# Attention probabilities scaled by GpSimd between pooling steps, then transposed by TensorE

**Profile.** The page is one execution under the profiler, slowest core; times in us unless marked ns, Lnnn a source line. Parts: engine busy times, 40 slices in busy tenths (PEclk is TensorE's granted clock), DMA queues, the critical chain, the costliest instruction groups (busy, mean ns, idle before and its releaser), DMA issues. The chain is left out here.

```text
span 2434.6 us, 36006 instructions
## 1 busy us (share of the span) xinstructions
PE 2227.7 (92%) x12721; PEld 1709.7 (70%) x12722; DVE 1597.5 (66%) x1935; ACT 1252.1 (51%) x1430; POOL 464.9 (19%) x494
## 2 busy tenths in 40 slices
PE   6989999989999917999999999999999999999958
PEld 4757887766788715777777777777777777777732
DVE  4486225559534325888767777677888878888826
ACT  3265223326423204676656556566677766666632
POOL 0030000042000030322222122212323222222210
PEclk9999999898999957999999999999999999999978
DMA  7200333520133244999878878787999988899648
GB/s 230 78 14 24 99 100 109 176 76 1 31 105 103 87 140 141 360 351 338 290 286 291 293 278 312 262 313 290 337 352 360 356 295 319 307 332 335 237 182 330
DMA packets 224714, 542.85 MB, mean 223 GB/s; under 512 B 28630, under 2 KB 101503, under 8 KB 224586
## 3 DMA queue, kind: packets, MB, share of 16 engines
q1 hardware_dynamic: 201338, 488.71, 56.9%
q0 software_dynamic: 21728, 48.50, 5.5%
q10 hardware_dynamic: 1584, 4.79, 0.5%
HBM read 510.97 MB, written 35.81 MB: 225 GB/s over the span
## 5 line engine op out<-in xcount | busy, mean ns | idle before, releaser
L1252 DVE TENSOR_TENSOR w_lo_e<-raw_e,w_hi_e 128x2048 fp32r<-128x2048 f32 x384 | 877.9, 2291 | 233.3 <-ACT w_hi_e L1128 232.9
L1128 ACT ACTIVATE w_hi_e<-raw_e 128x2048 fp32r<-128x2048 f32 x384 | 734.5, 1914 | 147.5 <-PE banks L1371 135.0
L1366 PE MATMUL banks<-w_hi_e,x_hi 128*128 128x512 f32 x1024 | 333.9, 407 | 14.1 <-issue 9.6
L1366 PE MATMUL banks<-w_hi_e,x_lo 128*128 128x512 f32 x1024 | 323.1, 397 | 0.0
L1371 PE MATMUL banks<-w_lo_e,x_hi 128*128 128x512 f32 x1024 | 280.8, 396 | 0.0
L435 DVE TENSOR_TENSOR w_lo_m<-raw_m,w_hi_m 128x2048 fp32r<-128x2048 f32 (+2 forms) x56 | 118.2, 2111 | 205.1 <-ACT w_hi_m L430 204.7
L1366 PEld LDWEIGHTS banks<-w_hi_e,x_hi 128*128 128x128 f32 x1024 | 184.5, 190 | 62.2 <-issue 22.4
L1366 PEld LDWEIGHTS banks<-w_hi_e,x_lo 128*128 128x128 f32 x1024 | 194.0, 189 | 45.5
L1371 PEld LDWEIGHTS banks<-w_lo_e,x_hi 128*128 128x128 f32 x1024 | 193.5, 189 | 45.5
L567 PE MATMUL banks<-h_hi,w_hi_m 128*128 128x512 f32 x496 | 203.1, 409 | 14.8 <-DMA bias_rows<-in_pool_scale 10.7
L569 PE MATMUL banks<-h_hi,w_lo_m 128*128 128x512 f32 x496 | 193.9, 391 | 0.0
(11 more groups left out here) (256 smaller groups left out, 3306.1 us busy)
## 6 DMA issues: line engine op xcount, KB each, us to landing
raw_e<-in_w_up SPq DMA_DIRECT2D x256, 1024.0 KB, 10.7
raw_e<-in_w_down SPq DMA_DIRECT2D x128, 1024.0 KB, 10.9
raw_m<-in_w_in SPq DMA_DIRECT2D x34, 512.0 KB, 5.2
ys<-y_rows SPq DMA_DIRECT2D x32, 512.0 KB, 10.1
raw_m<-in_w_in SPq DMA_DIRECT2D x12, 1024.0 KB, 6.5
xs<-in_x SPq DMA_DIRECT2D x16, 512.0 KB, 6.0
raw_m<-in_w_attn_br SPq DMA_DIRECT2D x16, 512.0 KB, 4.1
raw_m<-in_w_out SPq DMA_DIRECT2D x8, 1024.0 KB, 5.0
```

What stands on the lines that cost most here:

```text
L1128: nc.scalar.activation(w_hi[:, h, :], raw[:, r, :], ACT.Copy).then_inc(hi_done, 1)
L1252: nc.vector.tensor_tensor(w_lo[:, h, :], raw[:, r, :], w_hi[:, h, :].bitcast(F32), ALU.subtract).then_inc(lo_done, 1)
L1366: nc.tensor.matmul(ps[:, bank + c, :], m[:, 2 * s + i, :], whi[:, i, 512 * c:512 * c + 512], start=s == 0 and i == 0 and which == 0, stop= ...
```

**Starting point.**

| | before |
|---|---|
| time, median of 3 | 2436.0 us (2435.38 to 2436.95) |
| profiled execution: its own time, its span | 2436.25 us, 2434.6 us |
| busy: TensorE, VectorE, ScalarE, GpSimd | 92%, 66%, 51%, 19% |
| attention of the first half: first score read (L924) of unit 1, of unit 8, of unit 32 | at 126.53, 149.26, 204.70 us |
| last output copy (L946) of the first half | at 212.53 us |
| GpSimd's pooling in the first half: 22 steps | 123.22 to 148.27 us; with one copy 23.6 us busy |
| pooling in the second half | 539.27 to 564.30 us |

**Reference program.**

```python
    scores = jnp.where(valid[None, :, None, None], scores, NEG_INF)
    sink = jnp.broadcast_to(sinks.astype(jnp.float32).reshape(1, 1, N_KV_HEADS, GROUP, 1, 1),
                            scores.shape[:-1] + (1,))
    probs = jax.nn.softmax(jnp.concatenate([scores, sink], axis=-1), axis=-1)[..., :-1]
    out = jnp.einsum('bnhgqk,bnkhd->bnqhgd', probs.astype(v.dtype), vb)
...
    for g, w in enumerate(POOL_WINDOWS):
        sl = slice(g * POOL_GROUP_WIDTH, (g + 1) * POOL_GROUP_WIDTH)
        c = cs0[:, :, sl]
        lower = jnp.pad(c, ((0, 0), (w - 1, 0), (0, 0)))[:, :S]
        total = c[:, 1:] - lower
        count = jnp.minimum(jnp.arange(1, S + 1), w).astype(jnp.float32)[None, :, None]
        outs.append(total / count - uf[:, :, sl])
```

**Patch.** ScalarE computes the exponential of the sink itself, one small activation for each of the two heads, in place of one on a difference that VectorE made; the subtraction is gone. The diagonals are gone: VectorE ends a unit's work at the reciprocal, and GpSimd multiplies the unit's 128x512 probabilities by it in place. TensorE then transposes them with the identity. GpSimd does one scaling for each unit and one pooling step behind each, until the 22 steps are used up. The reciprocal has two buffers and waits for the scaling of the unit two before.

```diff
--- before.py
+++ after.py
@@ -252,11 +252,8 @@
     wide = gate[:].rearrange("p a n -> p (a n)")
     win = [wide[:, 0:HIST + HALF], wide[:, HIST + HALF:2 * (HIST + HALF)]]
 
-    diag = [wide[:, 2 * (HIST + HALF) + 2 * P * i:][:, 0:2 * P] for i in range(3)]
-
     sumsq, rms, rstd = sb("sumsq", [P, TT]), sb("rms", [P, TT]), sb("rstd", [P, TT])
-    smax, negmax = sb("smax", [P, 2, 2]), sb("negmax", [P, 2, 2])
-    sdiff, sexp = sb("sdiff", [P, 2, 2]), sb("sexp", [P, 2, 2])
+    smax, negmax, sexp = sb("smax", [P, 2, 2]), sb("negmax", [P, 2, 2]), sb("sexp", [P, 2, 2])
     psum_row, den, rden = sb("prob_sum", [P, 2, 2]), sb("den", [P, 2, 2]), sb("rden", [P, 2, 2])
     logits = sb("logits", [P, TT, E])
     top, top_i, top_f = sb("top", [P, TT, 8]), sb("top_i", [P, TT, 8], U32), sb("top_f", [P, TT, TOPK])
@@ -294,7 +291,7 @@
     v_ready = sem("v_ready")
     rope_ready, rope_done = sem("rope_ready"), sem("rope_done")
     scored, max_done, exp_done = sem("scored"), sem("max_done"), sem("exp_done")
-    diag_done, pt_ready, pt_evac = sem("diag_done"), sem("pt_ready"), sem("pt_evac")
+    scaled, inverted, pt_ready, pt_evac = sem("scaled"), sem("inverted"), sem("pt_ready"), sem("pt_evac")
     pv_ready, o_evac = sem("pv_ready"), sem("o_evac")
     mix_ready, mix_hi, mix_evac = sem("mix_ready"), sem("mix_hi"), sem("mix_evac")
     q_hi_done, q_lo_done = sem("q_hi_done"), sem("q_lo_done")
@@ -507,7 +504,10 @@
                         nc.scalar.activation(probs[:, n % 4, 256 * hh:256 * hh + 256], scores[:, b, 256 * hh:256 * hh + 256],
                                              ACT.Exp, bias=negmax[:, b, hh:hh + 1], scale=HD ** -0.5,
                                              accum_out=psum_row[:, b, hh:hh + 1])
-                    nc.scalar.activation(sexp[:, b, :], sdiff[:, b, :], ACT.Exp, scale=HD ** -0.5).then_inc(exp_done, 1)
+                    for hh in range(2):
+                        head = 2 * (n % (HEADS // 2)) + hh
+                        ins = nc.scalar.activation(sexp[:, b, hh:hh + 1], sinks[:, head:head + 1], ACT.Exp, bias=negmax[:, b, hh:hh + 1])
+                    ins.then_inc(exp_done, 1)
                 if n >= 3:
                     m = n - 3
                     act.wait_ge(pt_ready, hf * UNITS + m + 1)
@@ -642,15 +642,14 @@
                     ins.then_inc(scored, 1)
                 if 3 <= n < UNITS + 3:
                     m = n - 3
-                    pe.wait_ge(diag_done, hf * UNITS + m + 1)
+                    pe.wait_ge(scaled, hf * UNITS + m + 1)
                     if m >= 2:
                         pe.wait_ge(pt_evac, hf * UNITS + m - 1)
                     for kk in range(2):
                         for hh in range(2):
                             c = P * (2 * kk + hh)
-                            ins = nc.tensor.matmul(ps[:, (6, 2)[m % 2], c:c + P],
-                                                   probs[:, m % 4, 256 * hh + P * kk:256 * hh + P * kk + P],
-                                                   diag[m % 3][:, P * hh:P * hh + P], start=True, stop=True)
+                            ins = nc.tensor.transpose(ps[:, (6, 2)[m % 2], c:c + P],
+                                                      probs[:, m % 4, 256 * hh + P * kk:256 * hh + P * kk + P], ident[:])
                     ins.then_inc(pt_ready, 1)
                 if n >= 4:
                     m = n - 4
@@ -756,17 +755,28 @@
             pool.wait_ge(proj_evac, hf * NPE + NPE)
             pool.wait_ge(rope_done, hf * len(ROPED) + len(ROPED))
             pool.wait_ge(merged_done, hf * KT)
-            for g, w in enumerate(POOL_WINDOWS):
-                src, n = u[:, g, :], 1
-                i = 0
-                while n < w:
-                    lo = 2 * n - 1
-                    st.link(nc.gpsimd.tensor_tensor(win[i % 2][:, lo:], src[:, lo:], src[:, lo - n:HIST + HALF - n], ALU.add))
-                    src, n, i = win[i % 2], 2 * n, i + 1
-                st.link(nc.gpsimd.tensor_scalar(pooled[:, g, :], src[:, HIST:], 1.0 / w, None, ALU.mult))
-                st.link(nc.gpsimd.tensor_tensor(pooled[:, g, 0:HIST], pooled[:, g, 0:HIST],
-                                                fix[:, bass.ds(hf, 1), HIST * g:HIST * g + HIST].rearrange("p a n -> p (a n)"), ALU.mult))
-                st.link(nc.gpsimd.tensor_tensor(pooled[:, g, :], pooled[:, g, :], u[:, g, HIST:], ALU.subtract))
+
+            def pooling():
+
+                for g, w in enumerate(POOL_WINDOWS):
+                    src, n = u[:, g, :], 1
+                    i = 0
+                    while n < w:
+                        lo = 2 * n - 1
+                        yield st.link(nc.gpsimd.tensor_tensor(win[i % 2][:, lo:], src[:, lo:], src[:, lo - n:HIST + HALF - n], ALU.add))
+                        src, n, i = win[i % 2], 2 * n, i + 1
+                    yield st.link(nc.gpsimd.tensor_scalar(pooled[:, g, :], src[:, HIST:], 1.0 / w, None, ALU.mult))
+                    yield st.link(nc.gpsimd.tensor_tensor(pooled[:, g, 0:HIST], pooled[:, g, 0:HIST],
+                                                          fix[:, bass.ds(hf, 1), HIST * g:HIST * g + HIST].rearrange("p a n -> p (a n)"), ALU.mult))
+                    yield st.link(nc.gpsimd.tensor_tensor(pooled[:, g, :], pooled[:, g, :], u[:, g, HIST:], ALU.subtract))
+
+            steps = pooling()
+            for m in range(UNITS):
+                pair = probs[:, m % 4, :].rearrange("p (h n) -> p h n", h=2)
+                pool.wait_ge(inverted, hf * UNITS + m + 1)
+                nc.gpsimd.tensor_tensor(pair, pair, rden[:, m % 2, :].unsqueeze(2).to_broadcast([P, 2, 2 * P]), ALU.mult).then_inc(scaled, 1)
+                next(steps, None)
+            assert next(steps, None) is None
             nc.gpsimd.tensor_copy(u[:, :, 0:HIST], u[:, :, HALF:HALF + HIST]).then_inc(hist_done, 1)
             assert st.n == MIX_POOL_STEPS, st.n
             x2_half = x2_dram.rearrange("(h t p) n -> h t p n", p=P, t=TT)
@@ -926,19 +936,15 @@
                     st.link(ins)
                     snk = sinks8[:, 2 * p:2 * p + 2]
                     st.link(nc.vector.tensor_tensor(smax[:, b, :], smax[:, b, :], snk, ALU.max))
-                    nc.vector.tensor_scalar(negmax[:, b, :], smax[:, b, :], -(HD ** -0.5), None, ALU.mult)
-                    nc.vector.tensor_tensor(sdiff[:, b, :], snk, smax[:, b, :], ALU.subtract).then_inc(max_done, 1)
+                    nc.vector.tensor_scalar(negmax[:, b, :], smax[:, b, :], -(HD ** -0.5), None, ALU.mult).then_inc(max_done, 1)
                 if 1 <= n <= UNITS:
                     m = n - 1
                     b = m % 2
                     dve.wait_ge(exp_done, hf * UNITS + m + 1)
                     st.link(nc.vector.tensor_tensor(den[:, b, :], psum_row[:, b, :], sexp[:, b, :], ALU.add))
-                    st.link(nc.vector.reciprocal(rden[:, b, :], den[:, b, :]))
-                    if m >= 3:
-                        dve.wait_ge(pt_ready, hf * UNITS + m - 2)
-                    for hh in range(2):
-                        ins = nc.vector.tensor_scalar(diag[m % 3][:, P * hh:P * hh + P], ident[:], rden[:, b, hh:hh + 1], None, ALU.mult)
-                    ins.then_inc(diag_done, 1)
+                    if m >= 2:
+                        dve.wait_ge(scaled, hf * UNITS + m - 1)
+                    nc.vector.reciprocal(rden[:, b, :], den[:, b, :]).then_inc(inverted, 1)
                 if n >= 4:
                     m = n - 4
                     blk, p = divmod(m, HEADS // 2)
```

**Estimate beforehand.** GpSimd's work in all 32 units, with VectorE waiting on it, was to bound each half: 22 units at 2.75 us plus ten at 2.0, 80.5 against 78.2, plus 1 to 2 for start-up; 7 us lost in all, 2443 us, range 2426 to 2460.

**Effect.** New time over old: 0.9976, so close to no change.

The changed kernel took 2429.95 us (median of 15, 2426.78 to 2432.13) against 2436.04 us (median of 15, 2432.01 to 2438.23): a ratio of 0.9976, with a 95% interval of 0.9968 to 0.9984, so 6.1 us faster. The profiled execution has a span of 2428.3 us.

The account below looks back on a forecast made before the run.

Parts of the forecast that it names:

- That VectorE sets the pace when GpSimd is quiet: Units without pooling beside them: VectorE's work follows on itself nearly without a gap, 2.31 us from first score read to next.
- That units with the scaling alone would take about 2.0 us: Last ten units of each half, with GpSimd's scaling but no pooling step: about 2.0 us each, 20 us together.
- That the maximum would wait for the scaling's end and the denominator for the step's: The 22 units with pooling: VectorE waits on GpSimd's scaling (1.27 us) and step (1.07), with 0.4 hand-over 2.75 us each.
- The start: Start of each half: start-up and the less regular steps add 1 to 2 us.
- The sum: Each half's units: 60.5 + 20 = 80.5 us against 78.2 us before; with start-up, 3 to 4 us lost.
- TensorE at half its clock for longer: TensorE, less busy, may be granted half its clock for longer, which could cost some 10 us more.
- The other side as forecast: Holds fall beside VectorE's PSUM score reads: pooling units 2.4 us, last ten 1.9, total 2424 us; faster by over 0.2%: 0.22.

**Why the prediction was wrong.**

The forecast was 2443 us, 7 us slower, with a chance of 0.62 on slower; the kernel took 2429.95 us, 6.1 us faster. In what follows a unit is one block of 128 queries and two heads; each half of the tokens has 32 of them, and an interval is the time from one unit's first score read by VectorE to the next one's, 31 in a half. A hold is a VectorE operation on SBUF (a maximum or an addition over two columns, say) that is kept waiting by an operation of GpSimd beside it, mostly until that one ends.

**The main cause of the gain** is where GpSimd's 22 pooling steps of a half stand. In a row they held VectorE's small SBUF operations two or three times a unit, and the first seven intervals took 22.7 us. Spread over the units of the kernel before they nearly cease to cost: the kernel before with that alone, one pooling step behind each unit, took 2419.41 us against 2436.48. That is 17.1 us, more than the whole change brings. It is the spacing and not only the freed start: with the steps begun behind the tenth unit, the kernel before took 2432.24 us in a row, and 2432.69 us in pairs from the eleventh unit on. The other parts of the change lose time. Scaling on GpSimd with the transposes brought it to 2425.89 us (+6.5; this is the changed kernel with only the sink term back on VectorE), and the sink term on ScalarE to about 2430 (+4). The forecast priced each part of the unit and did not price the order of GpSimd's work by itself.

In the changed kernel most of that gain is lost again, because its scaling pushes each step onto the small operations. Leaving the steps out made its halves 6.7 and 7.1 us shorter. In a row, the same steps cost the kernel before about 8.6 us a half (an estimate: its first seven intervals took 22.73 us, and 14.17 us where the steps came later). So some 1.9 and 1.5 of the 2.7 and 2.0 us by which the changed kernel's halves are shorter would be the spacing, and most of the rest the shorter end of a half (0.8 us). The changed kernel with its steps in a row was not run, so this split is worked out and not shown.

**That VectorE sets the pace when GpSimd is quiet** was wrong, and it was the first step. TensorE did: it was busy 54.59 of 55.4 us, and its three groups of matmuls, start to start, are 0.63 + 1.09 + 0.59 = 2.31 us, exactly the unit. VectorE had a little slack (50.02 us busy of the same 55.4), which is why one step a unit costs so little in the kernel before: 35.29 and 34.89 us for the 15 intervals behind the first seven, against 34.6.

**That units with the scaling alone would take about 2.0 us** failed with it. They took 1.83 and 2.72 us in turn, 2.27 on average. The pace is that of a loop over two units through all three engines: maximum, exponentials, sink activations, copy, product with v, scores, score reads. Moving the sink activations, 0.37 us, behind the copy shortened the pair from 4.55 to 4.18 us and the kernel to 2421.44 us. Without the pooling steps the pair was 4.55 us again, in one half as 2.47 + 2.08 and in the other as 1.84 + 2.71.

**That the maximum would wait for the scaling's end and the denominator for the step's** had the mechanism right and the places wrong. The scaling took 1.04 us, not 1.27, began with the score reads from PSUM and was over before the maximum. With the pooling steps left out and the scaling kept, the small operations took their usual 155 to 170 ns. Only the pooling step held, and mostly the maximum: 638 ns on average where it takes 160. So the 15 intervals behind the first seven took 2.59 us each, forecast 2.75.

**The start** was counted as a loss of 1 to 2 us. It is where the gain shows. GpSimd's first work now waits for the first unit's reciprocal, so the pipeline fills undisturbed, with first intervals of 1.08 and 1.94 us where they were 2.58 and 2.84. The first seven intervals took 16.3 and 17.2 us; the forecast had 7 times 2.75 and more.

**The sum** also compared 32 units after with 31 intervals before (78.2 us), which made the change 2 us a half worse than its own terms. In the first half the misses are: one unit too many, 2.0; the start, 4.5 (20.75 forecast, 16.29 measured); the middle, 2.4; and against them the last nine intervals, 3.1 longer than forecast. Before rounding they add up to 5.7 us, which is the distance between the 82.0 forecast (80.5 and 1.5 for the start) and the 76.3 measured up to the last unit's first read. Beyond that the end of the half got 0.8 us shorter, with transposes in place of the diagonals' matmuls, which the forecast did not count.

**TensorE at half its clock for longer**, named as a risk, did not decide anything. In the first half the granted clock was 0.52 from 126 to 140 us, against 0.63 before, and 1.00 from there on. It may have a part in the long fifth interval (4.14 us, and 3.81 with no pooling at all, where one step a unit in the kernel before has 2.48 with a granted clock of 0.76 over the same 14 us); how much of that is the clock was not separated.

**The other side as forecast**, holds that fall beside the reads from PSUM, is what happened to the scaling, but not to the steps behind it. Where the step stands in the scaling's place, as with one step a unit in the kernel before, the holds nearly hide.

**What to carry to other kernels.**

When GpSimd and VectorE share a stage, pace GpSimd so that each instruction starts as VectorE turns to reads from PSUM, one for each round, and try that order alone before any work is moved: here it gave 17.1 us alone and 6.1 us with the work moved as well. Before an engine is called the bottleneck, add up the start-to-start times of each engine in one round: here TensorE's gave the unit to the hundredth. Where no engine is full, look for a loop over several rounds, and move out of it what its next stage does not need, such as a sink term that only the denominator reads.

**What the runs showed of the hardware.**

- A hold depends on both instructions, and on how far GpSimd's has come. In the kernel before with one step a unit, beside GpSimd's 1.49 us multiplication by a constant (142.72 to 144.21), VectorE's maximum with two SBUF inputs at 143.66 ran in its normal 0.16 us, while the multiplication by a constant right behind it waited to 144.23. In the changed kernel the same maximum, begun 0.09 us behind the start of such a multiplication (146.48, beside 146.39 to 147.88), took 0.54 us and still ended 0.86 us before it. Beside an addition, the maximum waited to the end (157.40, the addition 157.38). For the multiplication this differs from the Trainium skill, SBUF — State Buffer, section "SBUF: two separate sides", by which whoever starts first has the shared port pair for the whole instruction; here the measurement decides.
- GpSimd's product of 128x512 with a factor broadcast along the row, in place, took 1.04 us; its subtraction of the same shape took 1.27 us. The operation alone does not set this: of the pooling's additions those over 525 and 527 columns took 1.06 us and the one over 513 columns 1.27 us. What does was not looked into.
- The price of GpSimd's work is in its timing: the same 22 instructions a half, paced or in a row in the kernel before, made 17.1 us of difference in the whole kernel.
